# Eight expert jobs: first, six in a loop, last, against all eight in one engine loop

### What is the reference?

```python
def swiglu(h, w_gate, w_up, w_down):
    return (jax.nn.silu(h @ w_gate) * (h @ w_up)) @ w_down

def moe_swiglu(h, w_router, w_gate, w_up, w_down):
    ...
    logits = (ht @ w_router).astype(jnp.float32)
    top_vals, top_idx = lax.top_k(logits, TOP_K)
    gates = jax.nn.softmax(top_vals, axis=-1)
    ...
    y = jnp.zeros((B * S, D), jnp.float32)
    for e in range(N_EXPERTS):
        y = y + gate_full[:, e:e + 1] * swiglu(ht, w_gate[e], w_up[e], w_down[e]).astype(jnp.float32)
```

### Which lines change?

The first and the last job are no longer written out: the loop of each compute engine runs over all eight jobs. What was done only for jobs that are not the first or the last is now done for all. Job 0 takes its second tile of rows from the same GpSimd gather as the others, and the semaphore y_kept starts at 2. The last job, too, transposes a set of next rows (GpSimd gathers the last expert's first tile once more for it) and splits three more pieces; SyncE raises the semaphores of three raw buffers without loading them. GpSimd, not ScalarE, waits for earlier stores of y, and hands this on in y_emptied. The table of constants gets 8 more float32 a partition.

```diff
 C_ROW = C_SLOT + E
-C_ALL = C_ROW + T * TOP_K * 4
+C_END = C_ROW + T * TOP_K * 4
+C_ALL = C_END + 8
 NOWHERE = 1e6
...
     c[:, C_SLOT:C_SLOT + E] = SEQ * np.arange(E)
-    row = c[:, C_ROW:].reshape(P, T, TOP_K, 4)
+    row = c[:, C_ROW:C_END].reshape(P, T, TOP_K, 4)
     token = np.arange(T)[None, :] * P + np.arange(P)[:, None]
...
             sem("rows_known"))
+        y_emptied = sem("y_emptied")
         gate_ready, y_kept, y_stored = sem("gate_ready"), sem("y_kept"), [sem("y_stored_0"), sem("y_stored_1")]
...
-        def is_first(j):
-            return isinstance(j, int) and j == 0
-
-        def is_last(j):
-            return isinstance(j, int) and j == E - 1
-
...
-            by_width(eng, 0, wide_job, narrow_job)
-            with eng.Fori(1, E - 1) as j:
+            with eng.Fori(0, E) as j:
                 by_width(eng, j, wide_job, narrow_job)
-            by_width(eng, E - 1, wide_job, narrow_job)
...
                 load_expert(e, e)
+            for i in range(SPLIT):
+                sp.wait_ge(lo_ready, (E - 1) * FFN_PIECES + J0 + FFN_PIECES + i - RAW + 1)
+                sp.sem_inc(landed[(J0 + i) % RAW], 16)
             choices = y_rows.rearrange("(t p k) d -> p t k d", p=P, k=TOP_K)
...
                 sp.wait_ge(y_last_stored[i], 16)
+                sp.wait_ge(x_rows_in[i], 16 * E)
             for t in range(T):
...
             pool.wait_ge(table_blank, 16)
-            payload = cst[:, C_ROW:C_ALL].rearrange("p (t k c) -> p t k c", t=T, k=TOP_K)
+            payload = cst[:, C_ROW:C_END].rearrange("p (t k c) -> p t k c", t=T, k=TOP_K)
             for t in range(T):
...
-            for t in range(T):
-                fetch(1, t)
+            fetch(0, 1)
+            fetch(1, 0)
+            pool.wait_ge(x2_turned, 2)
+            pool.wait_ge(x_rows_in[1], 16)
+            fetch(1, 1)
             for j in range(E):
-                if j + 2 < E:
+                if j > 0:
+                    for t in range(T):
+                        pool.wait_ge(y_stored[t], 16 * j)
+                pool.sem_inc(y_emptied, 1)
+                if j + 2 <= E:
                     pool.wait_ge(x_turned, 2 * (j + 2))
-                    fetch(j + 2, 0)
-                pool.wait_ge(y_kept, 2 * (j + 1))
+                    fetch(min(j + 2, E - 1), 0)
+                pool.wait_ge(y_kept, 2 * (j + 2))
                 for t in range(T):
...
                     pool.wait_ge(x2_turned, 2 * (j + 2))
-                    pool.wait_ge(x_rows_in[1], 16 * (j + 1))
+                    pool.wait_ge(x_rows_in[1], 16 * (j + 2))
                     fetch(j + 2, 1)
...
-            def y_free(j, t):
-
-                if not is_first(j):
-                    act.wait_ge(y_stored[t], 16 * j)
-
...
                 split_until(J0 + FFN_PIECES, j)
-                if not is_last(j):
-                    keep_turned_rows(j + 1)
-                    split_piece(J0, j + 1)
-                    split_piece(J0 + 1, j + 1)
+                keep_turned_rows(j + 1)
+                split_piece(J0, j + 1)
+                split_piece(J0 + 1, j + 1)
                 act.wait_ge(gate_ready, j + 1)
-                y_free(j, 0)
+                act.wait_ge(y_emptied, j + 1)
                 act.wait_ge(piece_used, j * FFN_PIECES + (J0 + FFN_PIECES - 1))
                 keep_y(j, 0, slice(0, COLS), slice(4, 5))
-                if not is_last(j):
-                    split_piece(J0 + 2, j + 1)
+                split_piece(J0 + 2, j + 1)
                 act.wait_ge(piece_used, j * FFN_PIECES + (J0 + FFN_PIECES))
...
                 swiglu_both_tiles(J0, fj, j)
-                if not is_last(j):
-                    keep_turned_rows(j + 1, 1)
-                    split_piece(J0, j + 1)
-                    split_piece(J0 + 1, j + 1)
+                keep_turned_rows(j + 1, 1)
+                split_piece(J0, j + 1)
+                split_piece(J0 + 1, j + 1)
                 act.wait_ge(gate_ready, j + 1)
+                act.wait_ge(y_emptied, j + 1)
                 act.wait_ge(piece_used, j * FFN_PIECES + (J0 + FFN_PIECES))
                 for t in range(T):
-                    y_free(j, t)
                     keep_y(j, t, slice(0, D), slice(4 + 2 * t, 6 + 2 * t))
-                if not is_last(j):
-                    split_piece(J0 + 2, j + 1)
+                split_piece(J0 + 2, j + 1)
             keep_turned_rows(0)
+            act.sem_inc(y_kept, 2)
             act.wait_ge(rows_cleared, 2)
...
                 first_slots = cst[:, C_SLOT:C_SLOT + E].unsqueeze(1).to_broadcast([P, T, E])
-                payload = cst[:, C_ROW:C_ALL].rearrange("p (t k c) -> p t k c", t=T, k=TOP_K)
+                payload = cst[:, C_ROW:C_END].rearrange("p (t k c) -> p t k c", t=T, k=TOP_K)
                 link(dve.tensor_tensor(slot_key[:], chosen[:], first_slots, ALU.mult))
...
-                if is_first(j):
-                    dve.wait_ge(table_in, 16)
-                else:
-                    dve.wait_ge(y_kept, 2 * j)
+                dve.wait_ge(table_in, 16)
+                dve.wait_ge(y_kept, 2 * j + 2)
                 dve.tensor_copy(gate_now[:].unsqueeze(1), table[:, bass.ds(j, 1), :, 2]).then_inc(gate_ready, 1)
...
                 split_until(J0 + FFN_PIECES, j)
-                if not is_last(j):
-                    keep_turned_rows(j + 1)
-                    for n in range(SPLIT):
-                        split_piece(J0 + n, j + 1)
+                keep_turned_rows(j + 1)
+                for n in range(SPLIT):
+                    split_piece(J0 + n, j + 1)
...
                 split_at[0] = J0 + SPLIT
-                if is_first(j):
-                    dve.wait_ge(x_turned, 2)
-                    one_hot(P)
                 dve.wait_ge(x2_hi_ready, j + 1)
...
                 swiglu_both_tiles(J0, fj, j)
-                if not is_last(j):
-                    keep_turned_rows(j + 1, 1)
-                    for n in range(SPLIT):
-                        split_piece(J0 + n, j + 1)
+                keep_turned_rows(j + 1, 1)
+                for n in range(SPLIT):
+                    split_piece(J0 + n, j + 1)
...
                         pe.wait_ge(fj["hT"], j * STEPS + s)
-                        if s == 1 and not is_first(j):
-
-                            pe.wait_ge(y_kept, 2 * j)
+                        if s == 1:
+
+                            pe.wait_ge(y_kept, 2 * j + 2)
                         for half in range(2):
...
                                 turn_hidden(j, s)
-                if not is_last(j):
-                    next_rows(j + 1, (6, 7))
+                next_rows(j + 1, (6, 7))
                 pe.wait_ge(fj["hT"], j * STEPS + STEPS)
...
-                    if not is_first(j):
-                        pe.wait_ge(y_kept, 2 * j)
+                    pe.wait_ge(y_kept, 2 * j + 2)
                     for half in range(2):
...
                         token_blocks(n + half, half, 0, 4)
-                    if is_first(j):
-                        pe.wait_ge(pick_ready, 2 * T)
-                        gather_slots((6, 7), x2_turned)
-                    else:
-                        pe.wait_ge(x_rows_in[1], 16 * j)
-                        turn_rows(1, (6, 7), x2_turned)
+                    pe.wait_ge(x_rows_in[1], 16 * j + 16)
+                    turn_rows(1, (6, 7), x2_turned)
                     take(n + 2, j)
...
                 pe.wait_ge(fj["hT"], j * STEPS + STEPS)
-                if not is_last(j):
-                    next_rows(j + 1, (1, 3))
+                next_rows(j + 1, (1, 3))
                 for half in range(2):
```

### Where does the old version spend its time?

One profiled execution on the slowest core, in us unless ns is written; L12 is line 12 of the kernel. 1 busy time (PEld: TensorE's weight loads), 2 busy tenths in 40 slices (PEclk: granted clock), 3 DMA queues, 4 the chain that ended last, 5 costly groups with the idle time before them and its releaser, 6 DMA issues.

```text
span 1676.1 us, 19532 instructions
## 1 busy us (share of the span) xinstructions
PE 1563.7 (93%) x7406; PEld 1289.3 (77%) x7407; DVE 1167.8 (70%) x888; ACT 978.6 (58%) x832; POOL 103.1 (6%) x76
## 2 busy tenths in 40 slices
PE   2998999999877999999998999999999999999995
PEld 2977788887666788788886788788888888887884
DVE  3755545445775788454444688788888888887885
ACT  2355443334475577443434577677777777776774
POOL 4500000000001200000000000000101001000000
PEclk9999999999997899999999899999999999999998
DMA  9841555554422799655555799999999999999993
GB/s 243 275 135 63 193 189 186 176 200 152 151 76 88 261 383 364 240 188 176 182 194 195 269 362 370 347 364 362 380 374 356 383 365 369 374 373 320 368 361 139
DMA packets 221783, 441.90 MB, mean 264 GB/s; under 512 B 10536, under 2 KB 10696, under 8 KB 221712
## 3 DMA queue, kind: packets, MB, share of 16 engines
q1 hardware_dynamic: 214608, 427.91, 72.6%
q0 software_dynamic: 7104, 12.98, 2.9%
HBM read 442.09 MB, written 10.53 MB: 270 GB/s over the span
## 4 chain that ended last, share of the span: by engine, by line
PE 87%; DVE 6%; DMA 2%; ACT 2%; issue 1%; SPq 0%; ACTq 0%; POOL 0%; POOLq 0%; DVEq 0%
PE ps L1147 27%; PE ps L1148 27%; PE ps L1149 27%; DVE w_lo L791 3%; DMA raw<-in_na_w_qkv 2%; PE ps L1490 1%; ACT w_hi L507 1%; PE ps L1247 1%; PE ps L1284 1%; PE ps L1261 1%; DVE sc L910 1%; DVE sc L894 1%; PE ps L1324 0%; DVE h L851 0%; PE ps L1326 0%
## 5 line engine op out<-in xcount | busy, mean ns | idle before, releaser
L791 DVE TENSOR_TENSOR w_lo<-raw,w_hi 128x2048 fp32r<-128x2048 f32 x404 | 941.8, 2335 | 354.6 <-ACT w_hi L507 352.4
L507 ACT ACTIVATE w_hi<-raw 128x2048 fp32r<-128x2048 f32 x404 | 773.5, 1915 | 352.2 <-PE ps L1149 320.4
L1147 PE MATMUL ps<-w_hi,act_hi 128*128 128x512 f32 x1376 | 546.0, 397 | 28.1 <-issue 15.8
L1148 PE MATMUL ps<-w_lo,act_hi 128*128 128x512 f32 x1376 | 539.6, 392 | 0.0
L1149 PE MATMUL ps<-w_hi,act_lo 128*128 128x512 f32 x1376 | 539.1, 392 | 0.0
L1147 PEld LDWEIGHTS ps<-w_hi,act_hi 128*128 128x128 f32 x1376 | 260.4, 189 | 86.4 <-issue 23.2
L1149 PEld LDWEIGHTS ps<-w_hi,act_lo 128*128 128x128 f32 x1376 | 260.4, 189 | 55.9
L1148 PEld LDWEIGHTS ps<-w_lo,act_hi 128*128 128x128 f32 x1376 | 260.8, 190 | 52.7
L1147 PE MATMUL ps<-w_hi,hT_hi 128*128 128x512 f32 x616 | 246.1, 400 | 0.0
L1149 PE MATMUL ps<-w_hi,hT_lo 128*128 128x512 f32 x616 | 244.1, 396 | 0.0
L1148 PE MATMUL ps<-w_lo,hT_hi 128*128 128x512 f32 x616 | 244.0, 396 | 0.0
(11 more groups left out here) (164 smaller groups left out, 854.4 us busy)
## 6 DMA issues: line engine op xcount, KB each, us to landing
raw<-in_moe_w_gate SPq DMA_DIRECT2D x112, 1024.0 KB, 7.3
raw<-in_moe_w_up SPq DMA_DIRECT2D x112, 1024.0 KB, 7.3
raw<-in_moe_w_down SPq DMA_DIRECT2D x112, 1024.0 KB, 7.1
raw<-in_ffn_w_gate SPq DMA_DIRECT2D x14, 1024.0 KB, 5.0
raw<-in_ffn_w_up SPq DMA_DIRECT2D x14, 1024.0 KB, 5.0
raw<-in_ffn_w_down SPq DMA_DIRECT2D x14, 1024.0 KB, 5.0
raw<-in_na_w_qkv SPq DMA_DIRECT2D x12, 1024.0 KB, 19.0
raw<-in_gqa_w_qkv SPq DMA_DIRECT2D x6, 1024.0 KB, 5.2
```

What stands on the lines that cost most here:

```text
L507: act.activation(w_hi[:, n % SPLIT], raw[:, n % RAW], ACT.Copy).then_inc(hi_ready, 1)
L791: dve.tensor_tensor(w_lo[:, n % SPLIT], raw[:, n % RAW], w_hi[:, n % SPLIT].bitcast(F32), ALU.subtract).then_inc(lo_ready, 1)
L1147: pe.matmul(out, hi, wh, start=start, stop=False)
L1148: pe.matmul(out, hi, wl, start=False, stop=False)
```

### How long did it take before?

| what | value |
|---|---|
| median of three runs | 1679.23 us (1678.2 to 1682.17) |
| the profiled execution's own time | 1677.96 us |
| its span | 1676.1 us, 19532 instructions |
| PE busy | 1563.7 us, 93% |
| DVE busy | 1167.8 us, 70% |
| ACT busy | 978.6 us, 58% |
| TensorE clock granted, mean | 0.975 of full |
| instruction queue (q8) | 52 packets, 0.85 MB |

### What did the forecast say?

TensorE was taken to set the pace, with changes only at handovers between jobs and in the tail. The terms -6.2 - 2 + 4 + 2.8 gave -1.4 us, so about 1677.8 us, range 1670.5 to 1685.0.

### What happened to the run time?

The kernel now needs 0.65% less time.

The changed kernel took 1666.53 us, the median of five runs (1665.58 to 1670.23), against 1678.2 us for five runs of the kernel before (1674.89 to 1682.17). The ratio is 0.9935, with a 95% interval of 0.9914 to 0.9957: faster by 0.65%, where 1677.8 us and a range from 1670.5 us had been forecast. The profiled execution took 1668.0 us, with a span of 1666.0 us.

A forecast was written before the change was run, and what follows sets the result against it.

The forecast's parts named there:

- The 32 bytes move tiles and no work; I count nothing: Constants table, 32 bytes a partition longer: tiles shift but no work is added, so no time was counted.
- With one loop, job 6 to 7 runs like 3 to 4, minus 6.2 us: TensorE's passage into the formerly written-out last job: 126.0 us should become 119.7 us as inside the loop, minus 6.2 us.
- The last job's needless work adds 2.8 us at the end: Tail after the last job: extra transposes of 0.87 us and one ScalarE split of 1.92 us, plus 2.8 us.
- The jump back from job 0 to 1 costs 4 us: Passage from job 0 to 1: a jump back replaces running on into the loop, plus 4 us, estimated from 4.7 us.
- Job 2 to 3, 4.7 us longer than the passages behind it, gets 2 us shorter: Passage from job 2 to 3: job 3 becomes the loop's fourth pass, not third, saving 2 of its 4.7 us.

### Why was the prediction wrong?

The forecast was 1677.8 us, no difference that counts, and the kernel took 1666.53 us, 11.3 us less. The main cause of the measured gain is the part to which the forecast gave nothing: the 32 bytes a partition. With the padding alone the kernel took 1671.0 us against 1677.18 us before, ratio 0.9959 (0.9944 to 0.9974). The loop alone gave 1673.9 us, ratio 0.9983 (0.9974 to 0.9992). The two ratios multiply to 0.9942, beside the 0.9935 (0.9914 to 0.9957) measured for both.

**"The 32 bytes move tiles and no work; I count nothing": this step failed.** They move the bias tile, which 12 transfers fill at the start in runs of 256 bytes, while the first weight pieces are loading. By the sizes of the tiles ahead of it (the constants' 3936 bytes are 61.5 times 64, all others whole multiples), and if the first of them starts on a multiple of 64, it began half of 64 bytes off; the padding takes that away. The DMA rate between 10 and 30 us went from 200 to 249 GB/s. With only the bias tile moved by 32 bytes it was 252 GB/s and the kernel took 1671.23 us (ratio 0.9966); with 64 bytes of padding it was 198 GB/s and 1676.24 us (ratio 0.9994). TensorE reaches the experts at 538.6 us on average in the four profiles with the tile moved by 32 bytes (537.44 to 539.51) and at 543.7 in four without (543.01 to 544.29): about 5.0 us, and the 6.2 us (padding alone) and 5.95 us (bias tile moved) of the medians agree with it within their intervals. What the hardware does differently inside such a transfer no run shows. The Trainium skill, DMA: Bandwidth & Descriptors, section How a descriptor splits into AXI transactions, says that a read which starts off a 256-byte boundary pays for the bytes between that boundary and its start. Here the bias is read from the same addresses in every kernel and the moved tile is the end that is written, and a shift by 64 bytes changed nothing (0.9994), so that rule does not explain these times.

**With one loop, job 6 to 7 runs like 3 to 4, minus 6.2 us: right.** From the first transpose of the hidden rows (the first hidden turn) of job 6 to that of job 7 it went from 126.0 to 119.7 us. In four profiles with a written-out last job it took 126.0 to 127.8 us, in four without 119.7 to 119.8. The mechanism is code that has to be loaded. Before, in the passage from job 6 to 7, TensorE's waits that no other engine explains (engine line, waited for, us, times, longest), and the instruction queues in 1521 to 1545 us:

```profile
PEld ps L1147 <- issue: 5.0, 2, 3.3
PE ps L1147 <- issue: 4.1, 2, 2.9
```

```profile
q8 instruction: 3, 0.05, 0.8%
q14 instruction: 2, 0.02, 0.2%
```

In the kernel after, all of the DMA from 1048 to 1642 us, five passes through the loop; no instruction queue is among the queues:

```profile
DMA packets 110021, 215.61 MB, mean 363 GB/s; under 512 B 5441, under 2 KB 5441, under 8 KB 110021
## 3 DMA queue, kind: packets, MB, share of 16 engines
q1 hardware_dynamic: 107429, 213.83, 99.3%
q0 software_dynamic: 2592, 1.79, 0.9%
```

TensorE's busy time in the passage (us, then busy us and instructions of PE, PEld, DVE, ACT, POOL, then granted clock, DMA share and GB/s), first before, then after:

```profile
1521.00:1553.00 32.00, 27.92 (x120) 22.25 (x119) 23.04 (x14) 20.34 (x15) 2.83 (x2) 0.95 0.89 308
```

```profile
1514.00:1540.00 26.00, 26.00 (x122) 21.45 (x121) 23.28 (x14) 20.36 (x15) 5.44 (x3) 1.00 1.01 355
```

Before, TensorE is idle for 4.1 of the 32 us, and the mean granted clock of the stretch is 0.95; after, it is busy throughout at 1.00. Instruction packets move at both of its waits: one in the microsecond from 1531, where the wait that ends at 1533.94 begins, and three in those from 1536, 1537 and 1538, just ahead of the wait that ends at 1539.72 or at its start. From the last hidden turn of job 6 to the first of job 7 it is 32.3 us against 26.05: 4.1 us of the difference is idle time, and 2.2 us is work done at the lower clock (some matmuls of the chain take 0.43 us there in place of 0.23). That it is the copy and not the last job was shown by cutting the loop of the changed kernel in two, passes 0 to 4 and 5 to 7: job 4 to 5, the first pass through the second copy, then took 124.6 us, with four packets in the instruction queues, and 6 to 7 stayed at 119.7; the kernel took 1671.26 us (ratio 0.997). The Trainium skill, Runtime: NRT & Kernel Launch, section Instruction fetch mechanics, says that a taken branch to code that isn't at hand forces a DMA fetch before execution goes on. The five instruction packets at this passage, and none in 594 us of later passes of one loop, fit that.

**The last job's needless work adds 2.8 us at the end: right in mechanism, short in size.** From the last hidden turn of the last job to the end of the program it is 28.8 us before and 32.2 after, plus 3.4. ScalarE takes the second half of y 2.65 us later after that turn, by the transposes and the split ahead of it, as forecast; the rest is in the store. The chain of waits at the end, before and after:

```profile
1656.19 0.70 ACT y_sb L715
...
1657.65 0.98 POOL y_rows L476
1658.93 2.10 DMA y_rows<-y_sb,to_row
1661.10 3.78 DMA x_rows<-y_rows
```

```profile
1645.34 0.68 ACT y_sb L721
...
1646.78 1.83 POOL y_rows L475
1648.91 2.11 DMA y_rows<-y_sb,to_row
1651.15 3.68 DMA x_rows<-y_rows
```

The store of y by GpSimd, 0.98 us long in the chain before, is 1.83 us long after; why, no run shows. All four profiles with the last job in the loop have an end of 32.2 to 32.4 us.

**The jump back from job 0 to 1 costs 4 us: wrong.** From the first hidden turn of job 0 to that of job 2 it took 373.8 us before and 373.3 after, 372.1 with the loop alone and 372.0 with two loops. From the last hidden turn of job 0 to the first of job 1 it took 46.4 us before and 47.9 after, 46.4 with the loop alone, 46.3 with two loops, and 46.4 to 49.2 in the five kernels with job 0 written out. Job 1 is the wide one and job 0 narrow, so the wide branch is new code in either program; the jump added nothing that these profiles show.

**Job 2 to 3, 4.7 us longer than the passages behind it, gets 2 us shorter: not the change's doing.** The traces before and after differ by 3.1 us there. But with 64 bytes of padding, where no code is changed, this passage took 121.1 us, and with only the last job taken into the loop 121.0, against 121.4 after. It ranges from 121.0 to 124.5 us over kernels that keep the first job written out, so one trace was too little to read it from. The traces show what it is made of. In all eight profiles two instruction packets move between the last hidden turn of job 2 and the first of job 3, and TensorE sits idle there for 1.0 to 3.0 us. In the kernel before and with the padding alone the mean granted clock of that stretch is 0.94 as well, in the other six it is 1.00. With the padding alone, then with only the bias tile moved (columns as above):

```profile
1036.06:1066.15 30.09, 27.82 (x122) 22.51 (x121) 23.33 (x14) 20.37 (x15) 5.04 (x4) 0.94 1.00 351
```

```profile
1036.92:1065.56 28.64, 26.35 (x122) 21.45 (x121) 23.35 (x14) 20.34 (x15) 5.04 (x4) 1.00 1.00 344
```

Both are idle for 2.3 us; the one at 0.94 is busy 1.5 us longer with the same matmuls. Why the wait and the clock differ from one execution to another is open.

So the loop's share by the profiles, -7.2 us (job 6 to 7 in the four kernels with a written-out last job, 126.9 on average, less 119.7) plus 3.5 at the end, is -3.7 us, and the medians give -3.3. With the two false terms left out, the 4 us and the 2 us, the forecast for the loop is -6.2 + 2.8 = -3.4 us. Of the 11.3 us by which the forecast was off, the padding is 5.0 to 6.2, the two false terms together 2.0, and the start from a median of 1679.2 us, where five runs give 1678.2, is 1.0; the rest, 2.1 to 3.3 us, is within the interval of the measured ratio (1663.8 to 1671.0 us).

### What carries over to other kernels?

When a change moves a tile's address, look for small-run DMA into that tile, and compare its rate with the tile moved by 32 bytes before calling it neutral: here it was worth more than the visible part of the change. A written-out copy of a body that is already a loop costs its first pass through new code (6.3 to 8.1 us here), and folding it into the loop pays only if the needless work at the end (3.4 us here) is less; with only the last job folded in, the total could not be told from no change (ratio 0.9989, 0.9977 to 1.0002). Read a small difference between two traces from several kernels that share the code there: over four kernels with the same code there, job 2 to 3 took 121.1 to 124.5 us, a spread as large as the 3.3 us that the whole loop gains.

### What did the runs show of the hardware?

- While a tile was filled in runs of 256 bytes beside loads of 1 MB, the DMA engines moved 198 to 200 GB/s in all with the tile at one place and 248 to 252 GB/s with it moved by 32 bytes; moved by 64 it stayed at 198.
- A loop pass of some 540 matmuls and as many weight loads, with a jump over the other branch, loaded no instruction packets once job 2 to 3 was over (none in 594 us), and in the second of two loops none from its second pass on, while the first pass through that second copy cost 4.9 us and the first pass through the written-out last job 6.3 to 8.1.
- An idle stretch of TensorE of 2.3 us at the same place in the program went with a mean granted clock of 0.94 over 30.1 us in one profile and of 1.00 over 28.6 us in another; the lower clock cost 1.5 us of busy time.
